# A decoder layer on eight cores: a new order of the jobs before x1, with half projections behind the steps of a triangular inverse

**Profile.** One profiled execution on the slowest core, in us unless ns is written; L12 is line 12 of the kernel. 1 busy time (PEld: TensorE's weight loads), 2 busy tenths in 40 slices (PEclk: granted clock), 3 DMA queues, 4 the chain that ended last, 5 costly groups with the idle time before them and its releaser, 6 DMA issues.

```text
span 266.7 us, 4607 instructions; the slowest of 8 cores (259.1 to 266.7 us)
## 1 busy us (share of the span) xinstructions
PE 187.6 (70%) x1857; PEld 120.1 (45%) x1857; DVE 128.1 (48%) x409; ACT 43.1 (16%) x100; POOL 76.9 (29%) x93
## 2 busy tenths in 40 slices
PE   8899999996966994899897100000598649965863
PEld 8689989873734682798464100000111001222520
DVE  1403867965590745623218783100499679900000
ACT  3435152230010076310012100200000000000000
POOL 3000002210100022000007077775177747745000
PEclk9999999999895997555699855555555555579979
DMA  7999999978594089980000169999999999999971
GB/s 191 333 349 343 328 354 323 334 251 315 167 305 167 2 267 318 332 349 2 0 2 9 25 197 274 324 336 345 317 336 318 332 338 314 340 323 329 315 271 51
DMA packets 13124, 67.51 MB, mean 253 GB/s; under 512 B 1584, under 2 KB 2608, under 8 KB 11440
## 3 DMA queue, kind: packets, MB, share of 16 engines
q0 software_dynamic: 9216, 33.56, 38.4%
q1 hardware_dynamic: 3888, 33.67, 38.0%
HBM read 66.90 MB, written 0.13 MB: 251 GB/s over the span
## 4 chain that ended last, share of the span: by engine, by line
PE 40%; POOL 13%; issue 12%; DVE 11%; another core or an unknown queue 10%; DMA 10%; ACT 3%; POOLq 0%; SPq 0%; DVEq 0%
POOL W L543 13%; PE PS L615 8%; PE PS L607 8%; DMA W<-in_v,E 7%; PE PS L599 3%; DMA E<-in_xt 2%; PE PS L836 2%; PE PS L621 2%; DVE E L1119 2%; PE PS L564 2%; DVE E L1084 1%; PE PS L854 1%; PE PS L628 1%; PE PS L820 1%
## 5 line engine op out<-in xcount | busy, mean ns | idle before, releaser
L890 PE MATMUL PS<-E 96*128 96x512 bf16 x64 | 32.5, 621 | 27.3 <-DVE E L1475 19.0
L1513 DVE SCALAR_TENSOR_TENSOR E<-W,PS 128x1024 f32<-128x1024 f32 x32 | 37.0, 1215 | 5.6 <-issue 4.3
L543 POOL DMA_INDIRECT W<-in_u,E x32 | 30.2, 945 | 22.5 <-issue 8.9
L543 POOL DMA_INDIRECT W<-in_v,E x32 | 30.0, 936 | 15.5 <-issue 12.4
L899 PE MATMUL PS<-W,E 128*32 128x256 f32 x256 | 23.4, 451 | 10.2 <-issue 5.1
L890 PEld LDWEIGHTS PS<-E 96*128 96x128 bf16 x64 | 4.6, 113 | 54.4 <-issue 42.5
L460 POOL TENSOR_TENSOR E<-E,MHALF 128x1 f32<-128x1 f32 (+4 forms) x8 | 6.6, 826 | 56.6 <-DVE E L1343 22.1
L615 PE MATMUL PS<-W,E 128*128 128x256 f32 (+1 forms) x96 | 22.1, 385 | 0.0
L607 PE MATMUL PS<-E,W 128*128 128x256 f32 x96 | 21.2, 379 | 0.0
L899 PEld LDWEIGHTS PS<-W,E 128*32 128x32 f32 x256 | 10.3, 124 | 23.7 <-issue 23.0
L615 PEld LDWEIGHTS PS<-W,E 128*128 128x128 f32 x96 | 17.9, 190 | 2.8 <-DMA W<-in_kv 0.3
(11 more groups left out here) (261 smaller groups left out, 280.1 us busy)
## 6 DMA issues: line engine op xcount, KB each, us to landing
W<-in_wq SPq DMA_DIRECT2D x2, 4096.0 KB, 22.6
W<-in_own SPq DMA_DIRECT2D x1, 4192.0 KB, 39.2
W<-in_gk SPq DMA_DIRECT2D x4, 1024.0 KB, 16.9
W<-in_w SPq DMA_DIRECT2D x2, 2048.0 KB, 16.3
W<-in_wout SPq DMA_DIRECT2D x1, 4096.0 KB, 18.0
W<-in_kv SPq DMA_DIRECT2D x1, 2048.0 KB, 23.8
W<-in_gq SPq DMA_DIRECT2D x1, 2048.0 KB, 44.6
W<-in_kv SPq DMA_DIRECT2D x1, 1056.0 KB, 8.6
```

Source lines behind the costliest of these rows:

```text
L543: g.indirect_dma_start(ring(n), None, dram["u" if n < OWN else "v"], bass.IndirectOffsetOnAxis(EROW[:, t:t + 1], 0)).then_inc(row_in[n % R ...
L890: last = mm(PS[:, k + i, :], SELX[0:PARTS * OWN, n % PAIRS], HB[0:PARTS * OWN, i * 512:(i + 1) * 512], start=True, stop=True)
L1513: v.scalar_tensor_tensor(JUNK[t % 2], ring(t), 1.0, PS[:, k:k + 2, :].rearrange("p k n -> p (k n)"), ALU.mult, ALU.mult, accum_out=DOTS[:, ...
```

**Timings so far.**

| what | value |
|---|---|
| time, median of 3 runs | 272.48 us (270.39 to 273.39) |
| span of the profiled execution, slowest core | 266.7 us (its device time is not given beside the span) |
| spans of the eight cores | 259.1 to 266.7 us |
| TensorE busy (matmul) | 187.6 us, 70% |
| VectorE / ScalarE / GpSimd busy | 128.1 / 43.1 / 76.9 us |
| moved by DMA | 67.51 MB, mean 253 GB/s; 33.56 MB of it by the gathers' queue |
| shares of the chain that ended last | PE 40%, POOL 13%, issue 12%, DVE 11%, another core or an unknown queue 10%, DMA 10% |

**Task.**

```python
def layer(x):                                  # x: 256 tokens x 1024, float32
    proj = rmsnorm(x, attn_norm) @ w_in        # q, kv, gates | qkv_b, z, a, b
    o_a = nsa(...)                             # 8 heads of 64: compressed, selected and window attention
    o_b = gdn(...)                             # 4 heads of 128: gated DeltaNet
    x1 = x + concat(o_a, o_b) @ w_out
    return x1 + peer(rmsnorm(x1, ffn_norm))    # product keys: 8 heads x 16 experts for each token

def gdn(...):
    conv = silu(causal_conv4(qkv)); q, k = l2norm(q), l2norm(k)
    a_mat = strict_lower((k * beta) @ k.T * decay); m = a_mat + eye
    u, w = solve(m, v * beta), solve(m, k * beta * exp(g))       # triangular
    ...                                                          # states, outputs, out norm, silu(z)

def peer(hf):
    s1, s2 = queries(hf @ w_query) @ subkeys   # top 16 of each, then top 16 of 256 sums -> eidx, gate
    act = gelu(einsum('td,thkd->thk', hf, u_tab[eidx]))
    return einsum('thk,thkd->td', gate * act, v_tab[eidx])
```

**Modification.**

1. Each engine gets its own list of jobs. Some projections are cut into two halves of the contraction: `("half", ...)` in TensorE's list runs the first half behind a `w32`, `w5`, `w6` or `r1` step, and the second half comes behind the following `p32`, `p5`, `p6` or `x`. `v` is cut into four jobs `vb`, of 128 columns each.
2. The activations and the first key/value weight come in three loads, interleaved; that projection runs chunk by chunk as they land. The squares are summed in threes and twos on VectorE, so three matmuls and not eight take the sum over partitions.
3. The weights from `own` on are loaded in pieces of about 0.5 MB (`own`, `gk3`, `gq`, `w1`, `wout`, `wq`), at most four outstanding. The second query weight waits for `vb 3` and `gq`, the first for `h1`; each holds one half of the query columns.
4. The keys' rotation goes from VectorE to GpSimd. The selection matrix, the iota and the zeroing of the coefficient tiles go to GpSimd's `kvv 1`, ahead of x1.
5. `w32` reads its stationary 32x32 blocks from diagonal blocks of a tile of 128 columns (`ADIAG`) and no longer from a dense tile (`ACB`).
6. A matmul of 512 columns (`fill`) stands ahead of `ot 1`. Softmax reciprocals are taken once for four units, and the output gain is multiplied into `Z` beforehand. The weight ring has 28 rows where it had 26.

```diff
+    tensor = first + [
+        ("w32", 1), ("half", "own"), ("p32", 1), ("own",),
+        ("w32", 2), ("half", "vb", 2), ("p32", 2), ("vb", 2),
+        ("w32", 3), ("half", "gq"), ("p32", 3), ("gq",),
+        ("w32", 4), ("half", "vb", 3), ("gqt", 0), ("gqt", 1), ("p32", 4), ("vb", 3), ("qt",), ("kt", 0), ("kt", 1),
+        ("w5",), ("half", "h1"), ("p5",), ("h1",), ("s", 0), ("s", 1),
+        ("w6",), ("half", "kvv", 0), ("h1t",), ("kc",), ("kq",), ("lq",), ("p6",), ("kvv", 0), ("c2k",), ("c2v",), ("vtok", 0), ("vtok", 1),
+        ("r1",), ("half", "kvv", 1), ("s", 2), ("s", 3), ("x",), ("kvv", 1), ("kct",), ("pt", 0), ("pt", 1),
+        ("r0",), ("sc",), ("pt", 2), ("pt", 3), ("og",), ("o", 0), ("o", 1), ("o", 2), ("o", 3), ("pct",), ("oc",),
+        ("ot", 0), ("y", 0), ("ot", 1), ("y", 1), ("h2t",)] + routed
...
-            sp.dma_start(OWNWT.rearrange("p c j n -> p (c j n)"), dram["own"]).then_inc(load_in["own"], 16)
-            sp.dma_start(flat(GQW), dram["gq"]).then_inc(load_in["gq"], 16)
+            def pieces(name, dst, src):
+
+                first, n = PIECES[name]
+                width = src.shape[-1] // n
+                for i in range(n):
+                    k = first + i
+                    if k >= AHEAD:
+                        sp.wait_ge(piece_in[k % AHEAD], 16 * (k // AHEAD))
+                    cols = slice(i * width, (i + 1) * width)
+                    sp.dma_start(dst[:, cols], src[:, cols]).then_inc(piece_in[k % AHEAD], 16)
+
+            pieces("own", OWNWT.rearrange("p c j n -> p (c j n)"), dram["own"])
+            pieces("gk3", flat(GK[3]), dram["gk"][3])
...
             full(sp, "h1")
-            sp.dma_start(flat(WQ[1]), dram["wq"][1]).then_inc(wq_in[1], 16)
-            full(sp, "v1", 1)
-            sp.dma_start(flat(WQ[0]), dram["wq"][0]).then_inc(wq_in[0], 16)
+            for i in range(2):
+                pieces(f"wq0_{i}", WQ[0][i].rearrange("p c j n -> p (c j n)"), dram["wq"][0, i])
+            full(sp, "vb", 3)
+            full(sp, "gq")
+            for i in range(2):
+                pieces(f"wq1_{i}", WQ[1][i].rearrange("p c j n -> p (c j n)"), dram["wq"][1, i])
...
-                    for c in range(DC):
-                        pe.wait_ge(s["xsq_ready"], 1 + c // (DC // 2))
-                        last = mm(b[:, 0:S], ONES, SQX[:, c], start=c == 0, stop=c == DC - 1)
-                    end(last)
+                    for i in range(2):
+                        for t in range(NT):
+                            kv1_step(t, i)
+                    for i, (lo, _) in enumerate(STEPS):
+                        pe.wait_ge(s["xsum_ready"], i + 1)
+                        last = mm(b[:, 0:S], ONES, SQX[:, lo], start=i == 0, stop=i == 2)
+                    end(last)
+                elif kind == "kv1":
+                    end(kv1_step(T, 2))
...
-                            last = mm(b[r, n * BLK:(n + 1) * BLK], ACB[r, n], ITB[r, 1, n], start=True, stop=True)
+                            last = mm(b[r, n * BLK:(n + 1) * BLK], ADIAG[r, n, r], ITB[r, 1, n], start=True, stop=True)
...
+            for job in TENSOR:
+                if job[0] == "half":
+                    run(job[1:], opens=True)
+                else:
+                    run(job)
```

More of the change, by code:

```diff
@@ L144 @@
 UNITS = [(br, g) for br in range(2) for g in range(GROUPS)]
[L147 to L173, removed]
@@ L176, with orders @@
-JOBS = job_list()
+def orders():
+    first = [("ssq",), ("kv1", 0), ("kv1", 1), ("rcol",), ("k", 0), ("gcol",), ("gb", 0), ("gb", 1), ("k", 1), ("kx", 0), ("kx", 1),
+             ("kk", 0), ("kk", 1), ("kvct", 0), ("kvct", 1), ("vb", 0), ("vb", 1)]
+    routed = [("q", 0), ("ss",), ("qyt", 0), ("sk", 0), ("q", 1), ("qyt", 1), ("sk", 1)]
+    routed += [(j, f) for f in range(HH) for j in ("rows", "gates")]
+    tensor = first + [
+        ("w32", 1), ("half", "own"), ("p32", 1), ("own",),
[7 rows of a table added]
+        ("ot", 0), ("y", 0), ("ot", 1), ("y", 1), ("h2t",)] + routed
+    lead = [first[n] for n in (0, 3, 1, 2)] + first[4:13]
+    vector = lead + [
[3 rows of a table added]
+        ("o", 2), ("o", 3), ("pcs",), ("oc",), ("norm",), ("y", 0), ("y", 1)] + routed
+    scalar = lead + [
[3 rows of a table added]
+        ("ot", 0), ("ot", 1), ("h2t",)] + routed
+    gpsimd = [("kx", 0), ("kx", 1), ("kk", 1), ("rot", 0), ("rot", 1), ("own",), ("w5",), ("gqt", 1), ("lq",), ("c2k",), ("kvv", 1), ("og",), ("ss",)]
+    return tensor, vector, scalar, gpsimd
@@ L177 @@
+TENSOR, VECTOR, SCALAR, GPSIMD = orders()
+JOBS = [j for j in TENSOR if j[0] != "half"]
 JOB = {j: n for n, j in enumerate(JOBS)}
-TAKEN = [JOBS[0], JOBS[2], JOBS[1], *JOBS[3:]]
+HALVED = [j[1:] for j in TENSOR if j[0] == "half"]
 HALF = P // 2
@@ L187 @@
 KV1W = 4 * DH + 2 * GH
-W_COLS = E0 + DC * KV1W
+W_COLS = E0 + 4096
 RING = W_COLS // D
+STEPS = ((0, 3), (3, 6), (6, 8))
+XKV_COLS = DC + DC * (S + KV1W)
+XKV0 = E0 + DC * KV1W - XKV_COLS
+AHEAD = 4
+PIECES, at = {}, 0
+for name, n in (("own", 8), ("gk3", 2), ("gq", 4), ("w1_0", 4), ("w1_1", 4), ("wout", 8),
+                ("wq0_0", 4), ("wq0_1", 4), ("wq1_0", 4), ("wq1_1", 4)):
+    PIECES[name] = (at, n)
+    at += n
 CHUNK = 8
@@ L243, in mat @@
             return take(NT * GW, at).rearrange("p (t h n) -> p t h n", t=NT, h=GH)
[L245 to L248, removed]
+        take(3 * D)
+        SQX = take(DC * S, 0).rearrange("p (c t) -> p c t", c=DC)
+        HT_AT = top[0]
         HT = take(DC * S).rearrange("p (c t) -> p c t", c=DC)
@@ L297, in build @@
         VBD = take(GROUPS * DH).rearrange("p (g d) -> p g d", g=GROUPS)
-        OC, OG, OG2 = take(P), take(GD), TMP[:, 0:GD]
-        OT = take(DC * OWN).rearrange("p (c t) -> p c t", c=DC)
+        OC, OG = (take(P, CV_AT + 4 * S + i * P) for i in range(2))
+        OG2 = TMP[:, 0:GD]
+        OT = take(DC * OWN, CV_AT + 5 * S).rearrange("p (c t) -> p c t", c=DC)
         def small(n):
@@ L349, in build @@
         YOUT = take(YW)
-        loads = "first params consts local own gq x fg subk wout".split()
+        loads = "first params consts local x fg subk kv0".split()
         load_in = {n: sem(f"{n}_in") for n in loads}
-        xt_in, kv_in, w1_in, wq_in = ([sem(f"{n}_in{i}") for i in range(2)] for n in ("xt", "kv", "w1", "wq"))
-        gk_in = [sem(f"gk_in{i}") for i in range(4)]
+        xkv_in, gk_in = ([sem(f"{n}_in{i}") for i in range(3)] for n in ("xkv", "gk"))
+        piece_in = [sem(f"piece_in{i}") for i in range(AHEAD)]
         ps_full = sem("ps_full")
@@ L383, in evacuated, with landed @@
             eng.wait_ge(ps_free[n % BANKS], n // BANKS + 1)
+        def landed(eng, name):
+            until = sum(PIECES[name])
+            for r in range(AHEAD):
+                n = (until - r + AHEAD - 1) // AHEAD
+                if n > 0:
+                    eng.wait_ge(piece_in[r], 16 * n)
         def bank(*job):
@@ L420, in _ @@
+            pieces("own", OWNWT.rearrange("p c j n -> p (c j n)"), dram["own"])
+            pieces("gk3", flat(GK[3]), dram["gk"][3])
+            full(sp, "kv1", 1)
+            pieces("gq", flat(GQW), dram["gq"])
             full(sp, "k", 1)
-            sp.dma_start(flat(W1[0]), dram["w1"][0]).then_inc(w1_in[0], 16)
+            pieces("w1_0", flat(W1[0]), dram["w1"][0])
+            pieces("w1_1", flat(W1[1]), dram["w1"][1])
             sp.dma_start(X, dram["x"]).then_inc(load_in["x"], 16)
@@ L482, in run @@
                     rsqrt(rsk[:, T], s["xk_rstd"])
+                elif kind == "rot":
+                    pool.wait_ge(s["xk_rstd"], T + 1)
+                    pool.wait_ge(load_in["local"], 16)
+                    evacuated(pool, "kk", 1)
+                    shape, half, hd = [P, 4, DH], [P, 4, DH // 2], DH // 2
+                    cos, sin = (local(n).rearrange("p (t d) -> p t d", t=NT)[:, T] for n in ("cos", "sin"))
+                    x = XK[:, T]
+                    link(g.tensor_tensor(x, x, bc(rsk[:, T], 2, shape), ALU.mult))
+                    g.tensor_tensor(ROT[0], x, bc(cos, 1, shape), ALU.mult)
+                    g.tensor_tensor(ROT[1][:, :, 0:hd], x[:, :, hd:DH], bc(sin[:, 0:hd], 1, half), ALU.mult)
+                    link(g.tensor_tensor(ROT[1][:, :, hd:DH], x[:, :, 0:hd], bc(sin[:, hd:DH], 1, half), ALU.mult))
+                    g.tensor_tensor(KR[:, T], ROT[0], ROT[1], ALU.add).then_inc(s["kr_ready"], 1)
                 elif kind == "own":
@@ L498, in run @@
                     g.tensor_tensor(QD, QC, EG, ALU.mult).then_inc(s["qd_ready"], 1)
+                elif kind == "kvv":
+                    full(pool, *job)
+                    for c in range(PARTS):
+                        link(g.tensor_copy(SELB[c * OWN:(c + 1) * OWN, :], IDENT[c * OWN:(c + 1) * OWN, c * OWN:(c + 1) * OWN]))
+                    parts = slice(0, PARTS * OWN)
+                    for i in range(2):
+                        ins = g.tensor_copy(SELX[parts].rearrange("p n (j i k) -> p n j i k", j=JJ, i=2)[:, :, :, i],
```

(79 more changed lines are left out.)

222 lines of the change are left out of this document (106 added, 116 removed), and 6 rows, old and new, of tables (scalar, vector).

**After the run.** Run time went down by 1.3%.

| | before | changed |
|---|---|---|
| time, median | 272.56 us (270.06 to 276.09, 20 runs) | 269.91 us (266.51 to 273.27, 20 runs) |
| mean span of the eight cores, over all executions with spans | 265.9 us (35, run beside the experiments) | 262.8 us (20) |
| spans in the profiled execution | 259.1 to 266.7 us | 257.2 to 271.1 us |
| TensorE / VectorE / GpSimd busy, slowest core | 187.6 / 128.1 / 76.9 us | 191.7 / 125.7 / 85.1 us |

The ratio of the times is 0.9866, with a 95% interval of 0.9818 to 0.9914: 1.3% faster, some 3.6 us. The profiled execution of the changed kernel took 272.92 us, with core 0 alone at 271.1 us and the others at 257 to 265 us.

A forecast was written before the change was run, and what follows sets the result against it. TensorE was taken to bound the kernel up to the routing after x1, with a fixed gather tail behind. 5.5 + 6 + 2 - 1.5 = 12 us off 272.48 us gave 260.5 us, range 252.5 to 269.5 us.

The forecast's parts named there:

- 5.5 us at the start: Start, up to the first projection's end: matmuls under three loads and five fewer matmuls end it near 13 us, 5.5 us gained.
- 6 us of the 8.7 us of stops in the middle: Own projection, fourth level and 16 matmuls after it: at most four pieces outstanding removes most late-fetch stops, 6 us gained.
- 2 us from the clock: Late, the 29 us from 107 us on: dense halves behind the inverse's steps hold TensorE's clock up, 2 us gained.
- 1.5 us given back: Keys' rotation on GpSimd, the fill matmul and later query weights cost 1.5 us of the gain.
- I take the tail's length as fixed: Gather tail behind the routing after x1: at 332 GB/s and DMA share 1.01 its length stays, so earlier x1 ends the kernel earlier.

**Why the prediction was wrong.**

The times in this section are means of the eight cores where no core is named. Idle and half clock are TensorE's, the levels are the four rounds of 32x32 products at the start of the triangular inverse, and w6 is the step of its 64x64 blocks.

**Main cause of the measured outcome.** The change made the kernel 3.6 us faster because TensorE runs longer at its full clock ahead of x1, because dense projections now stand behind the late steps of the inverse. As the mean of the cores its busy time at the half clock (1.2 GHz) before x1 fell from 25.1 to 12.9 us, which by halving is worth 6.1 us; its idle time rose from 12.2 to 15.1 us; x1 began 3.5 us earlier. With the two kvv projections (attention values of 128 tokens each) alone moved back to the early stretch, half-clock time went back to 21.1 us, x1 began 5.2 us later than in the changed kernel, and the kernel took 273.55 us beside 272.9 us for the kernel before. With four useless dense matmuls alone put ahead of w6 in the old kernel, half-clock time fell from 25.1 to 16.1 us and x1 began 1.2 us earlier. Both ways round the clock moves the start of x1. For the whole kernel the second run shows little: its medians lie 0.1 us apart, and its ratio, 0.9909 (0.9842 to 0.9976), rests on three of twelve executions.

**"5.5 us at the start": 1.0 us.** The prediction let the first projection run under three loads, with three matmuls in place of eight for the sum of squares. The step took core 0, where that projection had ended at 18.61 us, for the rule, and had it end near 13 us. On core 5 it had ended at 20.49 us. The same 2.1 MB have to land first either way. The timeline of the changed kernel on core 5 (start us, us, engine, what):

```profile
6.49 2.94 PE L658 MATMUL PS<-W,E 128*128 128x264 f32 x12 [0.28 <-DVE E L1575]
...
9.92 0.88 DVE L1575 TENSOR_SCALAR E<-W 128x256 f32<-128x256 f32 x3 [2.60 <-DMA W<-in_xkv]
...
10.86 2.94 PE L658 MATMUL PS<-W,E 128*128 128x264 f32 x12 [1.42 <-DVE E L1575]
...
11.73 0.62 DVE L1575 TENSOR_SCALAR E<-W 128x256 f32<-128x256 f32 x2
...
14.92 1.94 PE L658 MATMUL PS<-W,E 128*128 128x264 f32 x8
```

TensorE works on the first third early and then waits for the second; the last lands near 11.7 us, and the sum of squares and a quarter of the projection are still to do. It ends at 16.87 us here, and on core 0 at 19.25 us. The mean of the cores is 20.0 us before and 18.1 us after, so 1.9 us were gained and not 5.5. By the keys' products (`kk`) it is 43.2 us before and 42.2 us after: 1.0 us was left.

**"6 us of the 8.7 us of stops in the middle": they grew.** The prediction read two stops of core 0 (2.06 and 5.02 us) and 1.6 us of slow matmuls behind them as instructions that came late behind deeply queued loads, and expected a shallower queue to take most of them away. Core 0 had 7.1 us of such stops; six of the other cores had 2.2 to 3.1 us and one 5.2 us, so the 8.7 us were never there to take for the kernel. Idle in the levels went from 4.2 to 6.5 us, and 2.0 us of waiting for VectorE came up ahead of the first level. Two stops of the changed kernel on core 5, each inside one product:

```profile
68.98 0.62 PE L781 MATMUL PS<-E 32*32 32x32 f32 x48
72.33 0.33 PE L781 MATMUL PS<-E 32*32 32x32 f32 x16 [2.73 <-issue]
...
78.80 0.33 PE L781 MATMUL PS<-E 32*32 32x32 f32 x16
80.99 0.61 PE L781 MATMUL PS<-E 32*32 32x32 f32 x48 [1.86 <-issue]
```

A product of 64 small matmuls depends on nothing in its middle, and the trace has a packet of the instruction queue at 70.0 and at 78.5 us. So the cause I named (instructions that arrive late) is borne out: with the first products in a quarter as many, wider matmuls the idle in the levels fell from 6.5 to 2.6 us. What failed is the cure I named, a shallower queue of loads. With at most four pieces outstanding the stops of over 1 us inside a run of 32x32 matmuls became more, from 8 to 19 on the eight cores (3.0 to 6.0 us a core), and with sixteen outstanding there were 13 (3.3 us). The median 16 KB packet of instructions took 0.96 us before, 0.93 us with four pieces and 0.95 us with sixteen, and in all three each stop ended 2.2 to 2.7 us after such a packet had begun. So nothing shows that deeply queued loads were what made the instructions late. Why the stops grew is open: the levels now take 29.5 us and not 36.3, with as many small matmuls, and the DMA engines are busy 98% of that time and not 66%. No run separates the two. The Trainium skill ("Runtime: NRT & Kernel Launch", Instruction fetch mechanics) has instructions fetched in blocks of 256, mostly hidden. By that page one level, 128 small matmuls and as many weight loads, uses up about one block (an estimate from its figure); that the fetch is hidden does not hold in this trace.

**"2 us from the clock": 6.1 us.** The prediction expected dense halves behind the inverse's steps to hold the clock up for part of the 29 us from 107 us on. The mechanism was right and the term three times too small. The step looked only at that window and not at what let the clock fall. Dense work behind the late steps and 4.2 us less idle between the levels and w6 (5.0 us before, 0.8 after) both count; the useless matmuls show that filling part of that idle alone brings x1 forward. The Trainium skill ("TensorE: Matmul & The Clock Gate", Why this matters for your kernels) advises against idle gaps between bursts of matmuls, and the trace agrees: with 5.0 us idle ahead of it the late stretch ran at 0.50, with part of them filled by dense matmuls at 0.75 on core 5.

**"1.5 us given back": 1.0 us, and 1.3 us gained.** The prediction named the keys' rotation on GpSimd, the matmul added ahead of `ot 1` and the later query weights. The added matmul showed: from the start of x1's first product to the end of its last it took 8.1 us and not 7.1. The query weights did not: the query projection began 2.0 us after x1's last product in both kernels. From there to the first gather it took 15.3 us and not 16.6; no run shows which part of the change did that. So from x1's first product to the first gather it was 25.8 us before and 25.4 us after. More was taken back by idle elsewhere: 2.0 us of waits for VectorE ahead of the first level and 2.1 us more behind w6. What of it the keys' rotation brought is not shown.

**"I take the tail's length as fixed".** The tail runs from the first gather to the end. In the profiled executions it went from 113.9 to 117.2 us as the mean of the cores, and four variants of the changed kernel had 116.3 to 117.6 us. With the ring of gathered rows put back to 26 alone it was 116.8 us, so the ring is not the cause. With two variants of the old kernel at 114.3 and 115.8 us and one profile of each, the size is uncertain and the cause open. The profiled execution of the kernel before was also a short one, with a mean span of 263.4 us where its executions average 265.9. Over all timed executions the mean span of the cores fell by 3.1 us (265.9 to 262.8), near the 3.5 us at x1.

In sum, the range ended at 269.5 us and the time is 269.91 us. The forecast of 12 us off, for 260.5 us, added two large terms read on one core that was no typical one (5.5 and 6 us, where 1.0 us came of the first and a loss of the second), and undersized the only term that the kernel lives on.

**What to carry to other kernels.**

Keep an account of TensorE in three terms over a stretch that it bounds: work, idle, and half of the busy time at the half clock; here idle and clock account for the step at x1 within half a microsecond for the change. Very small matmuls lose less than half (a product of sixteen took 1.94 us at half clock and 1.14 us at full), so such an account gives an upper bound where they fill the stretch. Dense jobs are worth placing where the work is thin, and a few useless dense matmuls in a wait are a cheap test of whether the clock costs anything. Read stops and starts on all cores before one of them is made a term of a sum.

**What the runs showed of the hardware that was not expected.**

- A stretch in which TensorE is recorded busy for 18.70 of 19.20 us can run at half clock throughout. Its matmuls were small ones (64x64 and 128x32 among them), and 5.0 us of idle stood ahead of it.
- Four matmuls that compute nothing, ahead of such a stretch, shortened it from 19.20 to 14.80 us on core 5, and x1 began 1.2 us earlier as the mean of the cores although they took time themselves.
- Inside a run of 32x32 matmuls TensorE stopped for 1.0 to 4.0 us at a time in the changed kernel, and the stops go with the number of instructions: "issue" in the levels on core 5 was 6.1 us with 64 recorded matmuls in each first product and 1.0 us with 16.
- Each such stop, in the kernel before, the changed one and the one with sixteen pieces outstanding, ended 2.2 to 2.7 us after a 16 KB packet of the instruction queue had begun, and the median packet took 0.93 to 0.96 us in all three, however many loads were queued.
- Four matmuls of 32x32 in place of one with 128x128 stationary values and 32 columns are cheaper on TensorE here: 3.7 us against 8.4 us for the first products of the four levels on core 5.
